# Gate and up products with the two parts of x in one moving operand, factors spread by transposes, and two pieces of the chunk loop exchanged

**Profile.** One profiled execution on the slowest core, in us unless ns is written; L12 is line 12 of the kernel. 1 busy time (PEld: TensorE's weight loads), 2 busy tenths in 40 slices (PEclk: granted clock), 3 DMA queues, 4 the chain that ended last, 5 costly groups with the idle time before them and its releaser, 6 DMA issues.

```text
span 1165.3 us, 27242 instructions
## 1 busy us (share of the span) xinstructions
PE 1141.8 (98%) x10716; PEld 1058.9 (91%) x10716; DVE 795.8 (68%) x1464; ACT 565.7 (49%) x1005; POOL 2.1 (0%) x11
## 2 busy tenths in 40 slices
PE   7999999999999999999999999999999999999998
PEld 6999999999978899999989999989999788999997
DVE  4666666889746866666686666677885568666665
ACT  4444444586234544444454444456843445444443
POOL 0000000000000000000000000000000000000000
PEclk8999999999999999999999999999999989999999
DMA  6666665754000466666556666666530014666663
GB/s 190 193 185 181 187 190 163 186 143 138 4 2 15 135 195 184 188 186 181 179 165 186 187 185 182 187 166 164 146 93 4 3 55 141 198 184 182 187 188 126
DMA packets 243958, 173.45 MB, mean 149 GB/s; under 512 B 14428, under 2 KB 228596, under 8 KB 243892
## 3 DMA queue, kind: packets, MB, share of 16 engines
q1 hardware_dynamic: 243892, 172.50, 50.8%
HBM read 171.43 MB, written 1.05 MB: 148 GB/s over the span
## 4 chain that ended last, share of the span: by engine, by line
PE 84%; DVE 9%; ACT 4%; issue 1%; DMA 1%; SPq 0%; ACTq 0%; DVEq 0%
PE bank L1361 24%; PE bank L1362 23%; PE bank L1363 23%; PE bank L1374 9%; DVE wlo L820 2%; DVE xlo L849 1%; PE bank L1368 1%; ACT whi L531 1%; DMA raw<-in_ffn_w_gate_dram 1%; PE bank L1500 1%; ACT work L646 1%; PE bank L1499 0%; DVE work L989 0%; PE bank L1675 0%; ACT xhi L547 0%
## 5 line engine op out<-in xcount | busy, mean ns | idle before, releaser
L820 DVE TENSOR_TENSOR wlo<-raw,whi 128x1024 fp32r<-128x1024 f32 (+1 forms) x322 | 392.7, 1221 | 242.6 <-ACT whi L531 242.1
L1361 PE MATMUL bank<-xhi,whi 128*128 128x256 f32 x1696 | 484.5, 286 | 6.7 <-DVE xlo L849 5.9
L1362 PE MATMUL bank<-xlo,whi 128*128 128x256 f32 x1696 | 480.6, 283 | 0.0
L1363 PE MATMUL bank<-xhi,wlo 128*128 128x256 f32 x1696 | 480.5, 283 | 0.0
L531 ACT ACTIVATE whi<-raw 128x1024 fp32r<-128x1024 f32 (+1 forms) x322 | 339.4, 1055 | 286.8 <-PE bank L1363 261.6
L1361 PEld LDWEIGHTS bank<-xhi,whi 128*128 128x128 f32 x1696 | 325.7, 192 | 13.8 <-issue 8.5
L1362 PEld LDWEIGHTS bank<-xlo,whi 128*128 128x128 f32 x1696 | 325.9, 192 | 3.7 <-issue 0.5
L1363 PEld LDWEIGHTS bank<-xhi,wlo 128*128 128x128 f32 x1696 | 325.8, 192 | 0.0
L1361 PE MATMUL bank<-whi,hhi 128*128 128x512 f32 x352 | 138.7, 394 | 1.2 <-DVE hlo L935 1.0
L1362 PE MATMUL bank<-wlo,hhi 128*128 128x512 f32 x352 | 138.0, 392 | 0.0
L1363 PE MATMUL bank<-whi,hlo 128*128 128x512 f32 x352 | 137.0, 389 | 0.0
(11 more groups left out here) (220 smaller groups left out, 1025.6 us busy)
## 6 DMA issues: line engine op xcount, KB each, us to landing
raw<-in_ffn_w_gate_dram SPq DMA_DIRECT2D x88, 512.0 KB, 3.9
raw<-in_ffn_w_up_dram SPq DMA_DIRECT2D x88, 512.0 KB, 3.9
raw<-in_ffn_w_down_dram SPq DMA_DIRECT2D x88, 512.0 KB, 3.5
raw<-in_w_in_dram SPq DMA_DIRECT2D x32, 512.0 KB, 3.9
raw<-in_w_out_dram SPq DMA_DIRECT2D x16, 512.0 KB, 3.9
raw<-in_w_q_up_dram SPq DMA_DIRECT2D x4, 384.0 KB, 3.3
xtok<-in_x_dram SPq DMA_DIRECT2D x4, 256.0 KB, 5.8
raw<-in_w_in_dram SPq DMA_DIRECT2D x4, 256.0 KB, 4.2
```

What stands on the lines that cost most here:

```text
L820: V_.tensor_tensor(wlo[:, b.slot, 0:width], raw[:, b.slot, 0:width], whi[:, b.slot, 0:width].bitcast(F32), ALU.subtract).then_inc(lo_ready, 1)
L1361: mm(out, hi, mhi, start=start, stop=False, **kw)
L1362: mm(out, hi, mlo, start=False, stop=False, **kw)
L1363: return mm(out, lo, mhi, start=False, stop=stop, **kw)
```

**Old kernel.**

| | before |
|---|---|
| median of 3 runs | 1164.71 us (1164.21 to 1165.63) |
| the profiled execution's own time | 1167.3 us |
| its span | 1165.3 us, granted clock 0.993 |
| TensorE matmul busy | 1141.8 us (98%), 10716 instructions |
| VectorE busy | 795.8 us (68%), 1464 |
| ScalarE busy | 565.7 us (49%), 1005 |
| chain that ended last | TensorE 84%, VectorE 9%, ScalarE 4% |
| DMA | 173.45 MB, mean 149 GB/s, 50.8% of the 16 engines |

**Reference program.**

```python
def _swiglu(h, w_gate, w_up, w_down):
    return (jax.nn.silu(h @ w_gate) * (h @ w_up)) @ w_down

for l in range(DEPTH):        # DEPTH = 2
    x = x + 0.5 * _swiglu(_rms_norm(x, ffn1_norm[l]), ffn1_w_gate[l], ffn1_w_up[l], ffn1_w_down[l])
    p = _rms_norm(x, mix_norm[l]) @ w_in[l]
    y = concat(_rms_norm(mla(p[..., :MLA_IN])), _rms_norm(rwkv7(p[..., MLA_IN:])))
    x = x + y @ w_out[l]
    x = x + 0.5 * _swiglu(_rms_norm(x, ffn2_norm[l]), ffn2_w_gate[l], ffn2_w_up[l], ffn2_w_down[l])
```

**Modification.** x's high and low parts lie side by side in `xboth`, 512 columns for each of the eight tiles of the model width. A gate or up block now takes, for each of them, one product of `whi` with all 512 columns and one of `wlo` with the high part's 256. The bank then holds two halves that have to be added: ScalarE copies the second half out, and VectorE adds the first. The norm's factor on the up side is left out there and applied at the residual, with `root` in place of 0.25. Factors that were spread over the partitions by a product with the identity are spread by a transpose. In the second chunk the scores and the gate tile have changed places. The diff:

```diff
--- before.py
+++ after.py
@@ -243,7 +243,7 @@
             + (pair("tb") if k == 1 else [])
             + [y for b in range(2) for y in (pair(FILLS[k][b]) if b < len(FILLS[k]) else [])
                + ([f"t{k}_{b}"] if k < LEVELS else []) + [f"p{k}_{b}"]]]
-         + ["x0", "sc0", "u0", "gup_0", "s0", "y0", "bsum_0", "x1", "sc1", "u1", "gup_1", "s1", "y1", "bsum_1",
+         + ["x0", "sc0", "u0", "gup_0", "s0", "y0", "bsum_0", "x1", "gup_1", "u1", "sc1", "s1", "y1", "bsum_1",
             "x2", "gup_2", "u2", "sc2", "s2", "y2", "x3", "gup_3", "u3", "sc3", "y3", "pT0", "pT1", "pT2", "pv0", "pT3", "pT4", "pT5", "var",
             "yT0", "pv1", "yT1", "gvb", "rms", "sum0", "sum1", "sum2"])
 
@@ -273,8 +273,8 @@
         qkgain = sb("qkgain", [P, 2, ROPE])
         qkcol = sb("qkcol", [P, 2])
         xtok = sb("xtok", [P, 2, D])
-        xhi = sb("xhi", [P, DT, SEQ], F32R)
-        xlo = sb("xlo", [P, DT, SEQ], F32R)
+        xboth = sb("xboth", [P, DT, 2, SEQ], F32R)
+        xhi, xlo = xboth[:, :, 0, :], xboth[:, :, 1, :]
         raw = sb("raw", [P, RING, 1024])
         whi = sb("whi", [P, RING, 1024], F32R)
         wlo = sb("wlo", [P, RING, 1024], F32R)
@@ -365,7 +365,7 @@
         w_used = sem("w_used")
         x_ready = sem("x_ready")
         tanh_done, hhi_done, hlo_done = sem("tanh_done"), sem("hhi_done"), sem("hlo_done")
-        h_steps = sem("h_steps")
+        h_steps, low_copied = sem("h_steps"), sem("low_copied")
         once = sem("once")
         x_turned, out_done = sem("x_turned"), sem("out_done")
 
@@ -374,6 +374,7 @@
                                                                                        ["rb", "sum0", "sum1", "sum2"])
         mix_dve, mix_act, mix_pe = Steps(sem("mix_dve"), MIX_V), Steps(sem("mix_act"),
                                                                        MIX_A), Steps(sem("mix_pe"), MIX_P)
+        H_STEPS = 5
         ONCE = 7
 
 
@@ -571,12 +572,20 @@
 
                 def down(f, parity):
                     tile = rnd * FT + f
-                    act.wait_ge(h_steps, tile * 4 + 9)
+                    done = (tile + 2) * H_STEPS
+                    act.wait_ge(w_used, tile_done(l, which, "gate", f))
+                    nc.scalar.activation(gs[:, parity, :], bank[4 + parity][:, SEQ:2 * SEQ],
+                                         ACT.Copy).then_inc(low_copied, 1)
+                    act.wait_ge(w_used, tile_done(l, which, "up", f))
+                    act.wait_ge(hlo_done, tile + 1)
+                    nc.scalar.activation(ft[:, 2 + parity, :], bank[6 + parity][:, SEQ:2 * SEQ],
+                                         ACT.Copy).then_inc(low_copied, 1)
+                    act.wait_ge(h_steps, done + 2)
                     nc.scalar.activation(ft[:, parity, :], gs[:, parity, :], ACT.Tanh,
                                          scale=0.5).then_inc(tanh_done, 1)
                     if not (isinstance(f, int) and f == 0):
                         split(ffn_block(l, which, "down", f))
-                    act.wait_ge(h_steps, tile * 4 + 12)
+                    act.wait_ge(h_steps, done + 5)
 
                     act.wait_ge(w_used, ffn_block(l, which, "up", 0).number + (f * 3 + 1))
                     nc.scalar.activation(hhi[:, parity, :], ft[:, 2 + parity, :], ACT.Copy).then_inc(hhi_done, 1)
@@ -812,7 +821,8 @@
         def _(dve):
             V_ = nc.vector
             dve.sem_inc(lo_ready, RING)
-            dve.sem_inc(h_steps, 8)
+            dve.sem_inc(h_steps, 2 * H_STEPS)
+            dve.sem_inc(hlo_done, 2)
 
             def split(b, width=1024):
 
@@ -883,7 +893,7 @@
                         dve.wait_ge(ffn_pe.sem, ffn_pe.at(l * 2 + which, f"sum{i}"))
                     else:
                         dve.wait_ge(w_used, tile_done(l, which, "down", FT - 1))
-                    V_.scalar_tensor_tensor(x_quarter(i), bank[i][:], 0.25, x_quarter(i), ALU.mult,
+                    V_.scalar_tensor_tensor(x_quarter(i), bank[i][:], root[:, 1, i % 2:i % 2 + 1], x_quarter(i), ALU.mult,
                                             ALU.add).then_inc(x_ready, 1)
                 return quarter_of
 
@@ -919,16 +929,20 @@
 
                 def down(f, parity):
                     tile = rnd * FT + f
+                    done = (tile + 2) * H_STEPS
                     g, u, t, h = bank[4 + parity], bank[6 + parity], ft[:, parity, :], ft[:, 2 + parity, :]
-
-                    dve.wait_ge(w_used, tile_done(l, which, "gate", f))
-                    V_.tensor_tensor(gs[:, parity, :], g[:, 0:SEQ], R[:], ALU.mult).then_inc(h_steps, 1)
-                    dve.wait_ge(w_used, tile_done(l, which, "up", f))
-                    V_.tensor_tensor(h, u[:, 0:SEQ], R[:], ALU.mult).then_inc(h_steps, 1)
-                    dve.wait_ge(h_steps, tile * 4 + 10)
-                    V_.tensor_tensor(h, h, gs[:, parity, :], ALU.mult).then_inc(h_steps, 1)
+                    silu = gs[:, parity, :]
+
+                    dve.wait_ge(low_copied, 2 * tile + 1)
+                    V_.tensor_tensor(silu, silu, g[:, 0:SEQ], ALU.add).then_inc(h_steps, 1)
+                    dve.wait_ge(h_steps, done + 1)
+                    V_.tensor_tensor(silu, silu, R[:], ALU.mult).then_inc(h_steps, 1)
+                    dve.wait_ge(low_copied, 2 * tile + 2)
+                    V_.tensor_tensor(h, h, u[:, 0:SEQ], ALU.add).then_inc(h_steps, 1)
+                    dve.wait_ge(h_steps, done + 3)
+                    V_.scalar_tensor_tensor(h, h, 0.25, silu, ALU.mult, ALU.mult).then_inc(h_steps, 1)
                     dve.wait_ge(tanh_done, tile + 1)
-                    dve.wait_ge(h_steps, tile * 4 + 11)
+                    dve.wait_ge(h_steps, done + 4)
                     V_.scalar_tensor_tensor(h, t, 1.0, h, ALU.add, ALU.mult).then_inc(h_steps, 1)
                     split(ffn_block(l, which, "down", f))
                     dve.wait_ge(hhi_done, tile + 1)
@@ -1390,13 +1404,12 @@
 
             def spread_rows(out, i):
 
-                return mm(out, root[:, 1, i:i + 1].to_broadcast((P, P)), ident, start=True, stop=True)
+                return turn(out, root[:, 1, i:i + 1].to_broadcast((P, P)))
 
             def spread_heads(b0):
 
                 for j in range(8):
-                    ins = mm(bank[b0 + j // 4][:, P * (j % 4):P * (j % 4 + 1)], sc[:, P * j:P * (j + 1)], ident,
-                             start=True, stop=True)
+                    ins = turn(bank[b0 + j // 4][:, P * (j % 4):P * (j % 4 + 1)], sc[:, P * j:P * (j + 1)])
                 return ins
 
             def norm_rows(st, stv, rnd, b0):
@@ -1421,8 +1434,10 @@
                     if wait is not None and t % 2 == 0:
                         wait(t // 2)
                     s = slice(P * t, P * (t + 1))
-                    ins = three(out, whi[:, b.slot, s], wlo[:, b.slot, s], xhi[:, t, :], xlo[:, t, :], t == 0,
-                                t == DT - 1)
+                    mm(out[:], whi[:, b.slot, s], xboth[:, t].rearrange("p s n -> p (s n)"), start=t == 0, stop=False,
+                       skip_group_check=True)
+                    ins = mm(out[:, 0:SEQ], wlo[:, b.slot, s], xhi[:, t, :], start=False, stop=t == DT - 1,
+                             skip_group_check=True)
                 return ins
 
             def ffn(l, which):
@@ -1433,7 +1448,7 @@
                     first = isinstance(f, int) and f == 0
                     b = ffn_block(l, which, "gate", f)
                     split_ready(b)
-                    pe.wait_ge(h_steps, (rnd * FT + f) * 4 + 2)
+                    pe.wait_ge(h_steps, (rnd * FT + f) * H_STEPS + 1)
 
                     def low_ready(i):
                         pe.wait_ge(ffn_dve.sem, ffn_dve.at(rnd, f"lo{i}"))
@@ -1441,7 +1456,7 @@
                     def row():
                         norm_rows(ffn_pe, ffn_dve, rnd, 0)
 
-                    column_tile(b, bank[4 + parity][:, 0:SEQ], low_ready if first else None,
+                    column_tile(b, bank[4 + parity], low_ready if first else None,
                                 row if isinstance(f, int) and f == 1 else None).then_inc(w_used, 1)
                     if isinstance(f, int) and f == 1 and which == 0:
                         pe.wait_ge(rows_in, l * ROWS_IN + ROWS_IN)
@@ -1450,7 +1465,8 @@
                 def up(f, parity):
                     b = ffn_block(l, which, "up", f)
                     split_ready(b)
-                    column_tile(b, bank[6 + parity][:, 0:SEQ]).then_inc(w_used, 1)
+                    pe.wait_ge(h_steps, (rnd * FT + f) * H_STEPS + 3)
+                    column_tile(b, bank[6 + parity]).then_inc(w_used, 1)
 
                 def down(f, parity):
                     first, last = isinstance(f, int) and f == 0, isinstance(f, int) and f == FT - 1
@@ -1460,7 +1476,7 @@
                         pe.wait_ge(ffn_dve.sem, ffn_dve.at(rnd, "row"))
                         if which == 0:
```

(4 more changed lines are left out.)

**Predicted.** TensorE, busy for 98% of the span, was taken to bound the kernel. 1164.7 - 15.8 (gate and up products) - 3.5 (transposes) - 2 (exchange) + 1.5 (last tiles of rounds) = 1144.9 us; predicted 1145, range 1139 to 1154.

**Outcome.** New time over old: 0.9891, so faster.

The changed kernel takes 1152.44 us (median of four runs, 1151.47 to 1153.65) against 1164.76 us (1164.21 to 1165.63). The ratio is 0.9891, with a 95% interval of 0.9878 to 0.9904: it is 11 to 14 us faster. Its profiled execution took 1152.25 us, with a span of 1150.4 us.

A forecast was written before the change was run, and what follows sets the result against it.

The forecast's parts named there:

- a trio made a pair: Feed-forward loop, gate and up products: 0.359 us falls to 0.348, saving 0.011 us, 1,408 times, all on the path.
- The size of this term, 15.8 us: Gate and up products of the feed-forward loop: 0.011 us saved 1,408 times gives 15.8 us.
- The added copies and the sum are hidden in the loop: Feed-forward loop, per tile: VectorE's chain grows by about 0.9 us, within a slack of 2.6 us.
- They cost 1.5 us at the ends of the rounds: Last tile of each round: less slack for the added ScalarE and VectorE work, so 1.5 us taken off the gain.
- The mixing stage gives 5.5 us: Mixing stages of both layers: 3.5 us from transposes and 2 us from the gate tile filling a wait.
- 3.5 by transposes: Mixing stage: 52 identity products become transposes, about 5 us of TensorE, of which 3.5 are counted.
- 2 by the exchange: Mixing stage, chunk 1: gate tile fills the scores' 1.15 us wait for the exponentials in both layers, about 2 us.
- The strongest way to be slower: Feed-forward tiles: ScalarE and VectorE chain ends 3 us later, TensorE waits 0.4 us in each of 88: 1180 us; slower 0.04.

**Why the prediction was right about the direction and put the gain too high.**

The forecast was 1145 us, 20 us less; the measured time is 1152.4, 12.3 us less. The main cause of the gain is the instruction saved in the gate and up products, where three products of 256 columns (a trio) became one of 512 and one of 256 (a pair). Some 5 us from the mixing stage come on top. By the traces the two give 10.0 and 5.2 us, of which 4.0 are given back at the ends and starts of the rounds. Point by point:

**The loop is bound by TensorE, and a trio made a pair shortens it: right.** A tile went from 8.500 to 8.387 us. When the 512-column product was split in two again and all else of the change left in, the tile was at 8.50 us. With the products of gate and up alone changed, the kernel took 0.9948 of the time before, some 6 us less.

**The size of this term, 15.8 us: wrong, and this is the step that missed most.** The prediction priced the pair as 0.228 us, read from the down products, where every product has 512 columns, plus 0.120 us, read from a stream in which every one has 256. In the changed kernel the two kinds alternate, and a pair takes 0.3525 us (a 512-column product mostly 0.232 to 0.242, a 256-column one 0.112 to 0.120, in a pattern that repeats every three pairs). So 88 tiles give 88 x 0.113 = 10.0 us. With the same products in another order, all of 512 columns in a block before all of 256, they took 0.228 and 0.119 us, almost the 0.228 and 0.120 of the prediction, the tile 8.307 us, and the kernel 1145.5 us, 0.9819 of the time before: the higher price comes from the order. It does not come from ScalarE and VectorE, since without the copies and sums the tile stayed at 8.387 us. Why TensorE loses time in this order no run shows: with two products of 512 columns and then two of 256 the tile took 8.293 us, so it is not a fixed price for each change of width.

The Trainium skill, page "TensorE: Matmul & The Clock Gate", section "Back-to-back issue gap", gives for an isolated product at full clock its columns divided by 2.4 GHz and about 2.5 ns more. An estimate from that page's figures puts the pair at 0.325 us and the trio at 0.3275, and the instruction saved at 2.5 ns. Here each product stands in a full stream with a weight load of its own, and the traces differ in size and in kind: the trio takes 0.3595 us, and the excess over the columns' own time is 13 ns for each product of a trio, 16 for one in a pair, and depends on the order.

**The added copies and the sum are hidden in the loop: right.** In the loop `hlo`, which the down products read, ended 2 us before its down product was due. The chain that makes it ended 0.46 us later in the tile than before (3.56 us after the tile's start for 3.10), where the prediction took 0.9.

**They cost 1.5 us at the ends of the rounds: too little.** The ends grew by 1.7 us, about as forecast. The starts of the rounds, of which the prediction said nothing, grew by 1.4 us, although the gate and up blocks in them are 0.9 us shorter; so about 2.3 us are lost there, and 4.0 in all. Without the copies and their sums, which leaves VectorE one operation less than even the kernel before had, the ends took 3.2 and the starts 3.0 us less than with them, so it is the chain through ScalarE and VectorE that costs there: at the end of a round only one down block, 2.7 us, hides the chain, and TensorE stood 0.74 us for `hlo`, for 0.32 before.

**The mixing stage gives 5.5 us (3.5 by transposes, 2 by the exchange): right, with the two parts differently sized.** The traces show 2.65 us in the first layer's stage, 5.2 for both without the lower clock, and the transposes and the exchange alone brought the kernel to 0.9947 of the time before, about 6 us less. The heads' factors are spread in 0.79 us for 1.70, and the wait of 1.15 us for the exponentials is filled by the gate tile. The second chunk, in which it stood, became 1.23 us shorter (9.02 to 7.79 us), so of the 5.2 us about 2.5 come from the exchange and 2.7 from the transposes. Of the 52 identity products 8 stand in the feed-forward rounds, not in the mixing stage.

The sum with the measured terms: 1164.8 - 10.0 + 4.0 - 5.2 = 1153.6 us. The time before TensorE's first turning of x, which the edits do not touch, was 0.6 us shorter in the changed kernel's trace, which makes 1153.0 for the measured 1152.4. The strongest way to be slower, a chain through ScalarE and VectorE that outgrows its slack in every tile, did not come about: no down product in the middle of a round waited for the hidden tile.

**What to carry to other kernels.**

In this kernel's full TensorE stream of products of 256 and 512 columns an instruction saved was worth 7 to 12 ns, though the columns stayed the same, so merging products with the same weights paid. But what a mixed stream costs is read from a mixed stream, and the order of its products is worth trying: here it was worth another 7 us by the tiles (88 x 0.080) and took no instruction more. Work that is moved off the critical engine is hidden in the middle of a loop and appears at its ends: count the slack of the first and last iterations too. A change with several parts is best sized part by part; here two halves of 0.5% each multiplied to the whole, within the noise.

**What the runs showed of the hardware.**

The same products cost different amounts in different orders: for gate and up of one tile (16 products of 512 columns and 16 of 256) 5.640 us in alternation, 5.563 by twos and 5.559 by eights. Three products of 256 columns in place of each pair take 5.752. All of it repeats within 2 ns from tile to tile, and the 5.640 stays with ScalarE's copies and VectorE's sums left out.

Short stretches at half clock occur in the mixing stages in some executions: 6.8 us in the trace of the kernel before, at 932 us, where that stage took 192.2 us instead of 189.1, and 3.4 us in each of the two mixing stages of the kernel with the mixing part alone. Windows of that kernel's TensorE around the first:

```profile
350.00:358.00 8.00, 7.56 (x107) 1.00 0.01 2
359.00:361.50 2.50, 2.28 (x9) 0.50 0.00 0
362.00:370.00 8.00, 7.82 (x58) 1.00 0.00 0
```

TensorE had been busy for 7.56 of the 8 us ahead of it. The granted clock in these rows is either 0.50 or 1.00. The Trainium skill, page "TensorE: Matmul & The Clock Gate", section "What's actually happening", names these two levels, 1.2 and 2.4 GHz, as the only ones of this clock gate, and the traces agree. The 3.1 us that the stretch at 932 us cost are a quarter of what this change brings, so two traces are compared stage by stage and not by their spans alone.
